# RMS factor of the feed-forward block multiplied into h (VectorE and GpSimd) instead of into the gate and silu results, on 8 cores

## The chip, the cores and the metric

One Trainium2 chip, 8 cores. All run the same program on their own 2048 tokens (half of one of four sequences); they exchange nothing. The metric is the device time of the slowest core, in microseconds (us). T is 512 tokens; a core works in two passes (p = 0, 1) of 1024 tokens, each of two tiles (t = 0, 1).

## The reference

```python
def rmsnorm(x, g):
    x32 = x.astype(jnp.float32)
    y = x32 * lax.rsqrt(jnp.mean(x32 * x32, axis=-1, keepdims=True) + EPS)
    return (y * g.astype(jnp.float32)).astype(x.dtype)

def swiglu(h, w_gate, w_up, w_down):
    return (jax.nn.silu(h @ w_gate) * (h @ w_up)) @ w_down

# D = 2048, D_FF = 5632, 4 batches of 4096 tokens, one layer
h = rmsnorm(x, norm_mix_g)        # pooling mixer | spatial gating
x = x + concat([y_pool, y_sgu]) @ w_out
h = rmsnorm(x, norm_xattn_g)      # 4 heads, 256 memory tokens
x = x + memory_cross_attention(h, rmsnorm(mem, norm_mem_g), w_q, w_k, w_v, w_o)
h = rmsnorm(x, norm_ffn_g)
x = x + swiglu(h, w_gate, w_up, w_down)
return rmsnorm(x, final_norm_g)
```

## The kernel before

Activations lie with channels on the 128 partitions and tokens along the row: `xR[:, t, c, :]` is the residual, f32, chunk c of 16, tile t; `hT[:, t, c, :]` is h in bf16, what the matmuls of a block read. Weights come as panels of 1 MB (bf16 in SBUF) through four slots `wsl`. GpSimd issues their loads in one fixed order (`panel_plan`), each after its slot's last reader is done (`closed`); SyncE issues the loads and stores of x, y and of the "folds". TensorE, VectorE and ScalarE each run a program written out by hand, in order, with semaphores between them; PSUM has eight banks that are taken in rotation (`Banks`), and a bank is taken again when its old result is evicted.

A pass goes: values of the gating unit, projections `a` and `u`, `wo` (output projection), 16 score blocks (`SCORES`, the loop `for n, (hf, blk)`), values times Wo (`pv`, panels `vwo` 0 to 3, of 16 output chunks in groups of four), then the feed-forward block. In pass 0 the keys, values and two folded weight products (Wq with the keys, values with Wo) are made on the way: `KV_AFTER` says after which stage how many of these 32 steps stand. Steps 24 to 31 (`fv`, L549, weight panels `w_o`) each make one half of a `vwo` panel, which goes by a ring `xst` of two places to memory and is read back by GpSimd's queue (L446); a `vwo` load waits for the stores of its two steps.

In `pv`, each output (t, oc) is 8 matmuls of 128x512. VectorE evicts it with an addition into `xR` (L1218). ScalarE then writes `hT` = xR times the norm's gain (`to_h`, L798) and the square (L794), and VectorE adds the squares up (`add_square`, L1002). The order is panel by panel, in each t = 0 and then t = 1. TensorE sums the squares over the partitions by a matmul with ones (`stat`, L497), and ScalarE makes `rstd` = 1/rms from it by Ln and Exp (`rstd_of`, L804, L807). Since h has no 1/rms in it yet, gate and up start at once and the two `stat` stand behind the first and second gate outputs. The factor comes in later: VectorE multiplies the gate's bank by `rstd` into `sgt` (L1241), ScalarE takes silu in place (L957), VectorE multiplies by `rstd` again (L1246) and then by the up bank into `hid` (L1252). The block has three groups of 16, 16 and 12 panels' halves (`FF_GROUPS`), each with its down projection (L760).

At the end of a pass `to_y` (L1010) makes y on VectorE; of the last tile of pass 1, GpSimd makes four of 16 chunks (L469).

Of the kernel before, what the change touches and what calls it, by code (L numbers as in the profile page):

```python
# [14 lines left out]
KC = 16  # L15
T = 512
# [12 lines left out]

G_MIX, G_XATTN, G_MEM, G_FFN, G_FINAL, G_PSCALE, G_SGU = 0, 16, 32, 48, 64, 80, 88  # L30
# [8 lines left out]
            ("sc", 10): 1, ("sc", 11): 1, ("sc", 13): 1, ("sc", 14): 1, ("pv", 0): 2, ("pv", 1): 2}  # L39
# [120 lines left out]
def _program(known):  # L160
# [31 lines left out]
    with ExitStack() as es:  # L192
# [14 lines left out]
        rstd = [sb(f"rstd{i}", [128, T], F32) for i in range(2)]  # L207
# [6 lines left out]
        pnorm = [sb(f"pnorm{i}", [128, 2, NMEM], BF16) for i in range(2)]  # L214
# [81 lines left out]
        soft_dve = signal("soft_dve")  # L296
        banks = Banks(known.get("banks"))
# [45 lines left out]
        def sp_prog(sp):  # L343
# [73 lines left out]
        def pool_prog(gp):  # L417
# [15 lines left out]

            load_x(0, 0, 2)
            for j, what in enumerate(PANELS):
                s = SLOT[j]
                if j >= NSLOT:
                    gp.wait_ge(*summed.at("panel", BEFORE[j]))
                    gp.wait_ge(*w_land[s].at(BEFORE[j]))
                if what[0] == "wqk":  # L440
                    for st in range(16 + 4 * what[1] + 2 * what[2], 18 + 4 * what[1] + 2 * what[2]):
                        gp.wait_ge(*fold_place(st)[1].at(st))
                if what[0] == "vwo":
                    for st in range(24 + 2 * what[1], 26 + 2 * what[1]):
                        gp.wait_ge(*fold_place(st)[1].at(st))
                    gp.dma_start(out=wsl[s][:, :].rearrange("p (j n) -> p j n", j=2),  # L446
                                 in_=vwo_d[2 * what[1]:2 * what[1] + 2, :, :, :].rearrange("j p k n -> p j (k n)")
                                 ).then_inc(*w_land[s].tick(j))
                    continue
                src, n = source(what)  # L450
                gp.dma_start(out=wsl[s][:, 0:n], in_=src).then_inc(*w_land[s].tick(j))  # L451
                if j == 0:
                    load_x(0, 2, 4)
                elif j == 1:
                    load_x(0, 4, 8)
                elif j == 3:
                    load_x(1, 0, 8)
                    for i in range(2):
                        gp.dma_start(out=memT[:, 8 * i:8 * i + 8, :], in_=mem[:, 8 * i:8 * i + 8, :]
                                     ).then_inc(*mem_land[i].tick())  # L460
                    gp.dma_start(out=wsT[:], in_=wsT_d.rearrange("p (h t) -> p h t", h=8)).then_inc(*C_WST.tick())
                    gp.dma_start(out=bbc[:], in_=bbc_d.rearrange("p (h t) -> p h t", h=8)).then_inc(*C_BBC.tick())
                    gp.dma_start(out=poolw[:], in_=pool_w.rearrange("g (ic p) d -> p g ic d", p=128)
                                 ).then_inc(*C_POOLW.tick())
                    gp.dma_start(out=identb[:], in_=ident_d[:, :]).then_inc(*C_IDB.tick())
            gp.wait_ge(*rstd_done.at("fin", 1, 1))
            for c in range(KC - Y_POOL, KC):
                gp.wait_ge(*y_gain.at(c))
                gp.tensor_tensor(out=xR[:, 1, c, :], in0=xR[:, 1, c, :], in1=rstd[1][:], op=ALU.mult  # L469
                                 ).then_inc(*y_pool.tick(c))  # L470


        def pe_prog(pe):
# [133 lines left out]
            for p in range(NPASS):  # L607
# [105 lines left out]
                for i in range(4):  # L713
                    w, j = panel(p, "vwo", i)
                    w = w[:, :].rearrange("p (j k n) -> p j k n", j=2, k=8)
                    landed(j)
                    for t in range(2):
                        for oc in range(4 * i, 4 * i + 4):
                            b = bank("pv", p, t, oc)
                            if i == 0 and oc == 0:  # L720
                                for hf in range(2):
                                    pe.wait_ge(*dve_out.at("pt", p, hf, 4 * t + 3))
                            for k in range(8):
                                m = pe.matmul(ps[:, b, :], lhsT=w[:, (oc % 4) // 2, k, (oc % 2) * 128:(oc % 2 + 1) * 128],  # L724
                                              rhs=pT[:, k, t * T:(t + 1) * T], start=(k == 0), stop=(k == 7))
                            m.then_inc(*summed.tick("pv", p, t, oc))
                            if (t, oc) == (0, 0):
                                turn(14)
                            if (t, oc) == (0, 2):
                                turn(15)  # L730
                    close(j)
                    kv(p, "pv", i)
# [42 lines left out]
        def act_prog(act):  # L775
# [65 lines left out]
            for p in range(NPASS):  # L841
# [100 lines left out]
                for i in range(4):  # L942
                    for t in range(2):
                        for oc in range(4 * i, 4 * i + 4):
                            act.wait_ge(*dve_out.at("pv", p, t, oc))
                            to_h("ffn", G_FFN, p, t, oc, xR[:, t, oc, :])
                            square(xR[:, t, oc, :], T, "ffn", p, t, oc)
                    kv(p, "pv", i)
                rstd_of("ffn", p, 0)
# [40 lines left out]
        def dve_prog(dve):  # L990
# [72 lines left out]
            for p in range(NPASS):  # L1063
# [150 lines left out]
                order = [(t, oc) for i in range(4) for t in range(2) for oc in range(4 * i, 4 * i + 4)]  # L1214
                for nn, (t, oc) in enumerate(order):
# [10 lines left out]
                    if nn % 8 == 7:  # L1226
                        kv(p, "pv", nn // 8)
                add_square(T, "ffn", p, 1, KC - 1)
                nth = 0
                for gi, (f0, nf) in enumerate(FF_GROUPS):  # L1230
                    for i, t in tile_order(nf // 2, 0):
                        if gi == 0 and i == 0:
                            dve.wait_ge(*rstd_done.at("ffn", p, t))
                        for cc in range(2):
                            j = f0 + 2 * i + cc
                            dve.wait_ge(*summed.at("gate", p, t, j))
                            if nth + cc >= 2:
                                dve.wait_ge(*dve_out.at("upn", p, nth + cc - 2))
                            elif p > 0:
                                dve.wait_ge(*dve_out.at("upn", p - 1, 86 + nth + cc))  # L1240
                            dve.tensor_tensor(out=sgt[cc][:], in0=psum("gate", p, t, j), in1=rstd[t][:], op=ALU.mult  # L1241
                                              ).then_inc(*dve_out.tick("gate", p, t, j))
                        for cc in range(2):
                            j = f0 + 2 * i + cc
                            dve.wait_ge(*act_out.at("silu", p, t, j))
                            dve.tensor_tensor(out=sgt[cc][:], in0=sgt[cc][:], in1=rstd[t][:], op=ALU.mult  # L1246
                                              ).then_inc(*dve_out.tick("silu_r", p, t, j))
                        for cc in range(2):
                            j = f0 + 2 * i + cc
                            dve.wait_ge(*dve_out.at("silu_r", p, t, j))  # L1250
# [121 lines left out]
```

## Time and profile before

| | |
|---|---|
| runs shown | 2826.24 and 2977.82 us, median 2902.03 us |
| profiled execution | 2835.46 us |
| its span, slowest core | 2833.9 us |
| spans of the cores | 2816.9 to 2833.9 us |
| TensorE busy | 2769.4 us, 98% |
| VectorE, ScalarE, GpSimd busy | 1033.9, 548.2, 139.5 us |

The profile is of one execution, on core 4. The time beside the span, 2835.46 - 2833.9 = 1.6 us, is what lies before the first and behind the last instruction.

### The profile page before, as it was taken

The numbers are of one execution on the slowest core, as the hardware profiler recorded it, in microseconds if no ns is written. First come the engines' busy times: TensorE is split into PE (matmuls) and PEld (weight loads), VectorE is DVE, ScalarE is ACT, GpSimd is POOL, SyncE is SP. The second block draws the span as 40 slices with busy tenths as digits, with TensorE's granted clock in tenths as the row PEclk, the third lists the DMA queues.
The fourth block names the chain that finished last, engine by engine and source line by source line (L and its number), as shares of the span: only waits on it lengthen the run. The fifth ranks groups of instructions, "written<-read, shape, count | busy, mean of one in ns | idle before, by whom it ended". The sixth has DMA issues, their size and how long they took to land.

```text
span 2833.9 us, 36526 instructions; the slowest of 8 cores (2816.9 to 2833.9 us)
## 1 busy us (share of the span) xinstructions
PE 2769.4 (98%) x13596; PEld 1315.5 (46%) x13596; DVE 1033.9 (36%) x1649; ACT 548.2 (19%) x1040; POOL 139.5 (5%) x254
## 2 busy tenths in 40 slices
PE   6999899999999999999999999999999999999996
PEld 3565455544444444444444444444444444444443
DVE  4644333632222333122254653362222222212236
ACT  4301234610000111000153023560000000000012
POOL 2000000000000000000000000000000000000001
PEclk9999999999999999999999999999999999999998
DMA  9899976843444545443479345134444434444343
GB/s 233 135 149 166 185 175 164 189 86 67 82 77 80 120 104 127 75 75 66 83 163 226 73 94 160 51 84 77 73 89 76 75 66 84 76 77 78 68 77 132
DMA packets 63868, 306.96 MB, mean 108 GB/s; under 512 B 7248, under 2 KB 8400, under 8 KB 37584
## 3 DMA queue, kind: packets, MB, share of 16 engines
q0 software_dynamic: 37344, 242.53, 46.5%
q1 hardware_dynamic: 26352, 62.09, 6.8%
q8 instruction: 113, 1.85, 0.3%
q14 instruction: 59, 0.48, 0.1%
HBM read 492.58 MB, written 26.74 MB: 183 GB/s over the span
## 4 chain that ended last, share of the span: by engine, by line
PE 93%; DMA 4%; DVE 1%; issue 0%; POOL 0%; ACT 0%; DVEq 0%; ACTq 0%; POOLq 0%; SPq 0%
PE ps L570 57%; PE ps L760 21%; PE ps L701 4%; PE ps L591 3%; PE ps L724 3%; DMA xst<-x 2%; PE ps L521 1%; DMA wsl<-w_v 1%; PE ps L549 1%; DMA wsl<-w_u 1%; PE ps L537 1%; DVE xT L1010 1%; PE ps L497 0%; PE ps L561 0%; DMA wsl<-vwo_s 0%
## 5 line engine op out<-in xcount | busy, mean ns | idle before, releaser
L570 PE MATMUL ps<-hT,wsl 128*128 128x512 bf16 x6656 | 1441.5, 379 | 0.0
L570 PEld LDWEIGHTS ps<-hT,wsl 128*128 128x128 bf16 x6656 | 650.8, 98 | 784.5 <-issue 3.4
L760 PE MATMUL ps<-ym,wsl 128*128 128x512 bf16 x2816 | 609.2, 379 | 0.0
L760 PEld LDWEIGHTS ps<-ym,wsl 128*128 128x128 bf16 x2816 | 275.5, 98 | 332.7 <-issue 1.1
L957 ACT ACTIVATE sgt<-sgt 128x512 f32<-128x512 f32 x176 | 110.6, 630 | 1379.8 <-DVE sgt L1241 1379.8
L1241 DVE TENSOR_TENSOR sgt<-ps,rstd 128x512 f32<-128x512 f32 x176 | 121.8, 692 | 469.9 <-PE ps L570 464.0
L1266 DVE TENSOR_TENSOR xT<-ps,xT 128x512 f32<-128x512 f32 x192 | 132.8, 692 | 436.5 <-PE ps L760 436.5
L1252 DVE TENSOR_TENSOR ym<-ps,sgt 128x512 bf16<-128x512 f32 x176 | 121.7, 692 | 341.1 <-PE ps L570 341.1
L570 PE MATMUL ps<-ym,wsl 128*128 128x512 bf16 x1024 | 224.0, 381 | 7.3 <-DVE xT L1177 7.3
L1002 DVE TENSOR_TENSOR sqacc<-sqacc,sq 128x512 f32<-128x512 f32 (+1 forms) x255 | 170.3, 668 | 10.0 <-ACT sq L794 4.9
L570 PEld LDWEIGHTS ps<-ym,wsl 128*128 128x128 bf16 x1024 | 100.5, 98 | 128.8 <-issue 10.6
L794 ACT ACTIVATE sq<-xT 128x512 f32<-128x512 f32 x210 | 130.1, 620 | 116.9 <-DVE xT L1266 95.9
L798 ACT ACTIVATE hT<-xT,gv_sb 128x512 bf16<-128x512 f32 x128 | 92.4, 722 | 208.7 <-DVE xT L1177 171.1
L591 PE MATMUL ps<-wsl,hT 128*128 128x512 bf16 x512 | 115.1, 387 | 15.9 <-DMA wsl<-w_v 15.9
L1246 DVE TENSOR_TENSOR sgt<-sgt,rstd 128x512 f32<-128x512 f32 x176 | 120.8, 687 | 27.0 <-ACT sgt L957 27.0
L701 PE MATMUL ps<-wsl,hT 128*128 128x512 bf16 x512 | 115.7, 379 | 0.0
L724 PE MATMUL ps<-ym,wsl 128*128 128x512 bf16 x512 | 112.0, 379 | 0.5 <-DMA wsl<-vwo_s 0.5
L1177 DVE TENSOR_TENSOR xT<-ps,xst 128x512 f32<-128x512 f32 x64 | 44.3, 691 | 156.3 <-PE ps L570 120.7
L591 PEld LDWEIGHTS ps<-wsl,hT 128*128 128x128 bf16 x512 | 50.8, 100 | 79.4 <-issue 22.3
L724 PEld LDWEIGHTS ps<-ym,wsl 128*128 128x128 bf16 x512 | 49.8, 98 | 59.4 <-issue 0.9
L701 PEld LDWEIGHTS ps<-wsl,hT 128*128 128x128 bf16 x512 | 49.2, 98 | 53.5
L451 POOL DMA_DIRECT2D wsl<-w_gate x44 | 23.3, 530 | 794.6 <-PE ps L570 629.7
(114 smaller groups left out, 1054.4 us busy)
## 6 DMA issues: line engine op xcount, KB each, us to landing
wsl<-w_gate POOLq DMA_DIRECT2D x44, 1024.0 KB, 10.0
wsl<-w_up POOLq DMA_DIRECT2D x44, 1024.0 KB, 9.4
xst<-x SPq DMA_DIRECT2D x128, 256.0 KB, 5.4
wsl<-w_down POOLq DMA_DIRECT2D x32, 1024.0 KB, 8.0
wsl<-w_out POOLq DMA_DIRECT2D x16, 1024.0 KB, 9.9
y<-xT SPq DMA_DIRECT2D x32, 512.0 KB, 10.4
wsl<-w_down POOLq DMA_DIRECT2D x16, 768.0 KB, 7.2
xT<-x POOLq DMA_DIRECT2D x16, 512.0 KB, 33.6
```

Source lines behind the costliest of these rows:

```text
L570: m = pe.matmul(ps[:, b, :], lhsT=w[:, k, cc * 128:(cc + 1) * 128], rhs=src[:, k, :], start=(k == 0), stop=(k == KC - 1))
L591: m = pe.matmul(ps[:, banks.bank["v", p, vp, blk], :], lhsT=hT[:, t, k, (blk % 4) * 128:(blk % 4 + 1) * 128], rhs=w[:, kk, :], start=(k == ...
L701: m = pe.matmul(ps[:, b, :], lhsT=hT[:, t, k, (blk % 4) * 128:(blk % 4 + 1) * 128], rhs=w[:, :].rearrange("p (k n) -> p k n", k=8)[:, k % ...
L724: m = pe.matmul(ps[:, b, :], lhsT=w[:, (oc % 4) // 2, k, (oc % 2) * 128:(oc % 2 + 1) * 128], rhs=pT[:, k, t * T:(t + 1) * T], start=(k == ...
L760: m = pe.matmul(ps[:, b, :], lhsT=w[:, k * PW + cc * 128:k * PW + (cc + 1) * 128], rhs=hid[t][:, k, :], start=(k == 0), stop=(k == nf - 1))
L794: act.activation(out=dst, in_=src, func=AF.Square).then_inc(*squared.tick(what, *key))
L957: act.activation(out=sgt[nth % 2][:], in_=sgt[nth % 2][:], func=AF.Silu).then_inc(*act_out.tick("silu", p, t, j))
L1002: dve.tensor_tensor(out=sqacc[t][:, 0:n], in0=sqacc[t][:, 0:n], in1=sq[sq_no[0] % 2][:, 0:n], op=ALU.add).then_inc(*sq_added.tick(what, *key))
L1241: dve.tensor_tensor(out=sgt[cc][:], in0=psum("gate", p, t, j), in1=rstd[t][:], op=ALU.mult).then_inc(*dve_out.tick("gate", p, t, j))
L1246: dve.tensor_tensor(out=sgt[cc][:], in0=sgt[cc][:], in1=rstd[t][:], op=ALU.mult).then_inc(*dve_out.tick("silu_r", p, t, j))
L1252: dve.tensor_tensor(out=hid[t][:, 2 * i + cc, :], in0=psum("up", p, t, j), in1=sgt[cc][:], op=ALU.mult).then_inc(*dve_out.tick("up", p, t, j))
L1266: dve.tensor_tensor(out=xR[:, t, oc, :], in0=psum("dn", p, gi, t, oc), in1=xR[:, t, oc, :], op=ALU.add).then_inc(*dve_out.tick("dn", p, gi ...
```

## The change

- h is normalised before gate and up read it. Of tile 0, VectorE makes chunks 0 to 6 in one operation each (xR times gain times `rstd`, `scalar_tensor_tensor`, as in `to_y`), and GpSimd chunks 7 to 15; of tile 1, VectorE makes 0 to 12 and GpSimd 13 to 15 (`BY_POOL`). For GpSimd's chunks ScalarE first writes xR times gain, f32, into one of four places of `xst` (`gain`), and GpSimd multiplies that by `rstd` into `hT`.
- In `pv` the order of the work is tile by tile instead (`PV`): pass 1 makes all of t = 0 and then all of t = 1, pass 0 has one panel of t = 1 in between. The `stat` of tile 0 moves to the third output of what is left (`pv_tail`); that of tile 1 stands behind the first gate output.
- Silu reads the gate's bank and writes `sgt`; both multiplications by `rstd` (L1241, L1246) go.
- Of the 8 `fv` steps of pass 0, six now stand after score blocks 9 to 14 and two in `pv`; before it was four (10, 11, 13, 14) and four.
- GpSimd's multiplications stand in its queue between the loads of gate and up panels; the staging of x for pass 1 on SyncE waits for the last one of pass 0, as it writes `xst` too. Some small tensors change their place in SBUF.

```diff
+BY_POOL = [list(range(7, 16)), [13, 14, 15]]
...
-            ("sc", 10): 1, ("sc", 11): 1, ("sc", 13): 1, ("sc", 14): 1, ("pv", 0): 2, ("pv", 1): 2}
+            ("sc", 9): 1, ("sc", 10): 1, ("sc", 11): 1, ("sc", 12): 1, ("sc", 13): 1, ("sc", 14): 1, ("pv", 0): 2}
...
+PV = [[(0, 0), (1, 0), (0, 1), (2, 0), (3, 0), (1, 1), (2, 1), (3, 1)],
+      [(0, 0), (1, 0), (2, 0), (3, 0), (0, 1), (1, 1), (2, 1), (3, 1)]]
...
+def pv_tail(p):
+
+    order = pv_outputs(p)
+    return order[order.index((0, KC - 1)) + 1:]
...
+            sp.wait_ge(*pool_normed.at(0, 1, KC - 1))
             for n in range(32, 96):
                 stage(n)
...
+            def normalise(p, t, c):
+
+                gp.wait_ge(*gained.at(p, t, c))
+                gp.wait_ge(*rstd_done.at("ffn", p, t))
+                gp.tensor_tensor(out=hT[:, t, c, :], in0=xst[gains[0] % 4], in1=rstd[t], op=ALU.mult
+                                 ).then_inc(*pool_normed.tick(p, t, c))
...
+                if what == ("gate", 0):
+                    for c in BY_POOL[0][0:3]:
+                        normalise(p, 0, c)
+                elif what == ("up", 0):
+                    for c in BY_POOL[0][3:6]:
+                        normalise(p, 0, c)
+                elif what == ("gate", 1):
+                    for c in BY_POOL[0][6:]:
+                        normalise(p, 0, c)
+                elif what == ("up", 1):
+                    for c in BY_POOL[1]:
+                        normalise(p, 1, c)
...
+                        if (t, oc) == pv_tail(p)[2]:
+                            stat("ffn", p, 0)
...
                                 if gi == 0 and name == "gate" and cc == 0 and i == 0:
-                                    ready = lambda k: scaled.at("ffn", p, t, k)
+                                    ready = lambda k: h_normed(p, t, k)
                                 over_chunks(w, hT[:, t], p, t, cc, ready, name, p, t, f0 + 2 * i + cc)
-                                if (gi, i, t, name) == (0, 0, 0, "gate"):
-                                    stat("ffn", p, cc)
+                                if (gi, i, t, name, cc) == (0, 0, 0, "gate", 0):
+                                    stat("ffn", p, 1)
...
+                            if nn == 2:
+                                rstd_of("ffn", p, 0)
+                            if 3 <= nn < 3 + len(BY_POOL[0]):
+                                gain(0, BY_POOL[0][nn - 3])
...
+                for c in BY_POOL[1]:
+                    gain(1, c)
                 rstd_of("ffn", p, 1)
...
-                            act.activation(out=sgt[nth % 2][:], in_=sgt[nth % 2][:], func=AF.Silu
-                                           ).then_inc(*act_out.tick("silu", p, t, j))
+                            act.activation(out=sgt[nth % 2][:], in_=psum("gate", p, t, j), func=AF.Silu
+                                           ).then_inc(*act_out.tick("gate", p, t, j))
...
+                def normalise(t, c):
+
+                    if c == 0:
+                        dve.wait_ge(*rstd_done.at("ffn", p, t))
+                    dve.scalar_tensor_tensor(out=hT[:, t, c, :], in0=xR[:, t, c, :], scalar=gv[:, G_FFN + c:G_FFN + c + 1],
+                                             in1=rstd[t], op0=ALU.mult, op1=ALU.mult).then_inc(*normed.tick(p, t, c))
...
+                    if (t, oc) in tail and tail.index((t, oc)) in range(5, len(tail), 2) and early:
+                        normalise(0, early.pop(0))
                 add_square(T, "ffn", p, 1, KC - 1)
+                for c in early:
+                    normalise(0, c)
...
+                            if (gi, i, t) == (0, 0, 0):
+                                for _ in range(9 if cc == 0 else 4):
+                                    normalise(1, late.pop(0))
```

## Rows read from the trace of the kernel before

**Rows 1.** The page, busy time of each engine
```profile
PE 2769.4 (98%) x13596; PEld 1315.5 (46%) x13596; DVE 1033.9 (36%) x1649; ACT 548.2 (19%) x1040; POOL 139.5 (5%) x254
```
**Rows 2.** TensorE's waits, whole span: us in total, times, longest
```profile
PE ps L591 <- DMA wsl<-w_v: 15.9, 3, 8.8
...
PE ps L687 <- ACT pnorm L922: 2.8, 2, 1.5
PE ps L549 <- DVE ym L1193: 1.2, 2, 0.6
PE ps L724 <- DMA wsl<-vwo_s: 0.5, 1, 0.5
```
**Rows 3.** The chain in order of time, start of the first feed-forward block
```profile
568.97 3.45 PE ps L570 x16
572.42 0.86 PE ps L497 x2
573.28 3.45 PE ps L570 x16
576.73 0.86 PE ps L497 x2
577.59 214.11 PE ps L570 x992
```
**Rows 4.** Groups by line and form: busy us, mean ns, idle before
```profile
L1241 DVE TENSOR_TENSOR sgt<-ps,rstd 128x512 f32<-128x512 f32 x176 | 121.8, 692 | 469.9 <-PE ps L570 464.0 <-ACT rstd L807 5.9
...
L1246 DVE TENSOR_TENSOR sgt<-sgt,rstd 128x512 f32<-128x512 f32 x176 | 120.8, 687 | 27.0 <-ACT sgt L957 27.0
...
L957 ACT ACTIVATE sgt<-sgt 128x512 f32<-128x512 f32 x176 | 110.6, 630 | 1379.8 <-DVE sgt L1241 1379.8
```
**Rows 5.** VectorE, last two outputs of `pv`, pass 0
```profile
567.42 0.69 DVE L1218 TENSOR_TENSOR xT<-ps,xT 128x512 f32<-128x512 f32 x1 [0.44 <-PE ps L724]
568.03 0.68 DVE L1002 TENSOR_TENSOR sqacc<-sqacc,sq 128x512 f32<-128x512 f32 x1
569.14 0.69 DVE L1218 TENSOR_TENSOR xT<-ps,xT 128x512 f32<-128x512 f32 x1 [0.44 <-PE ps L724]
```
**Rows 6.** ScalarE, last output of `pv` and the factors, pass 0
```profile
569.93 0.72 ACT L798 ACTIVATE hT<-xT,gv_sb 128x512 bf16<-128x512 f32 x1 [0.49 <-DVE xT L1218]
570.56 0.61 ACT L794 ACTIVATE sq<-xT 128x512 f32<-128x512 f32 x1
573.38 0.69 ACT L804 ACTIVATE rstd<-ps,eps_sb 128x512 f32<-128x512 f32 x1 [2.21 <-PE ps L497]
574.16 0.63 ACT L807 ACTIVATE rstd<-rstd 128x512 f32<-128x512 f32 x1
```
**Rows 7.** Line L1010 at 1486 to 1515 us, and at 2818 to 2825 us: ns min/median/max
```profile
L1010 DVE SCALAR_TENSOR_TENSOR xT<-xT,gv_sb,rstd x28: 743/744/745, 1486.7 to 1506.8; 128x512 f32<-128x512 f32 x28
...
L1010 DVE SCALAR_TENSOR_TENSOR xT<-xT,gv_sb,rstd x5: 739/1745/1748, 2817.9 to 2824.6; 128x512 f32<-128x512 f32 x5
```
**Rows 8.** GpSimd's multiplications, line L469: ns min/median/max
```profile
L469 POOL TENSOR_TENSOR xT<-xT,rstd x4: 1698/1705/1762, 2817.3 to 2822.4; 128x512 f32<-128x512 f32 x4
```
**Rows 9.** Windows of 2 us around two stalls: busy, PEclk, DMA share, GB/s
```profile
226.00:228.00 2.00, 0.00 (x0) 0.00 (x0) 0.41 (x2) 0.00 (x0) 0.53 (x1) 1.00 0.96 176
228.00:230.00 2.00, 1.59 (x16) 1.62 (x17) 0.89 (x2) 0.00 (x0) 0.00 (x0) 0.57 1.12 195
230.00:232.00 2.00, 2.00 (x9) 0.79 (x8) 1.84 (x3) 0.00 (x0) 0.00 (x0) 0.57 1.01 171
232.00:234.00 2.00, 2.00 (x11) 0.94 (x10) 0.00 (x0) 0.00 (x0) 0.00 (x0) 1.00 0.97 172
498.00:500.00 2.00, 0.74 (x4) 0.13 (x2) 0.95 (x4) 1.92 (x7) 0.00 (x0) 1.00 1.15 227
```
**Rows 10.** TensorE and GpSimd around score blocks 9 and 10, pass 0
```profile
459.32 3.62 PE L701 MATMUL ps<-wsl,hT 128*128 128x512 bf16 x16
462.77 0.39 PE L687 MATMUL ps<-identb,pnorm 128*128 128x128 bf16 x4
463.02 3.65 PE L549 MATMUL ps<-wsl,ym 128*128 128x256 bf16 x32
...
452.52 1.09 POOL L451 DMA_DIRECT2D wsl<-w_o  x2 [6.83 <-PE ps L687]
```
**Rows 11.** Issue to landing of the two loads at 452.5 us
```profile
DMA to landing us min/median/max: 9.8/11.8/13.7
```
**Rows 12.** Stores of the `fv` steps, 467 to 550 us: issue to landing
```profile
DMA to landing us min/median/max: 2.8/9.9/12.5
```

More of the change, by code:

```diff
@@ L205, in _program @@
         sqacc = [sb(f"sqacc{i}", [128, T], F32) for i in range(2)]
-        rstd = [sb(f"rstd{i}", [128, T], F32) for i in range(2)]
+        rstd = [sb(f"rstd{i}", [128, T], F32)[:, :] for i in range(2)]
+        pnorm = [sb(f"pnorm{i}", [128, 2, NMEM], BF16) for i in range(2)]
+        wsT = sb("wsT_sb", [128, 8, 128], BF16)[:, :, :]
+        bbc = sb("bbc_sb", [128, 8, 128], F32)[:, :, :]
+        poolw = sb("poolw", [128, 4, 2, 256], BF16)[:, :, :, :]
         rmix = [sb(f"rmix{i}", [128, T], F32) for i in range(2)]
@@ L296, in _program @@
         soft_dve = signal("soft_dve")
+        gained = signal("gained")
+        normed = signal("normed")
+        pool_normed = signal("pool_normed")
         banks = Banks(known.get("banks"))
@@ L468, in pool_prog @@
                 gp.wait_ge(*y_gain.at(c))
-                gp.tensor_tensor(out=xR[:, 1, c, :], in0=xR[:, 1, c, :], in1=rstd[1][:], op=ALU.mult
+                gp.tensor_tensor(out=xR[:, 1, c, :], in0=xR[:, 1, c, :], in1=rstd[1], op=ALU.mult
                                  ).then_inc(*y_pool.tick(c))
@@ L712, in pe_prog @@
                     kv(p, "sc", n)
-                for i in range(4):
+                for i, t in PV[p]:
                     w, j = panel(p, "vwo", i)
                     w = w[:, :].rearrange("p (j k n) -> p j k n", j=2, k=8)
[L716 to L732, printed above, removed]
+                    if t == 0:
+                        landed(j)
+                    for oc in range(4 * i, 4 * i + 4):
+                        b = bank("pv", p, t, oc)
+                        if i == 0 and oc == 0:
+                            for hf in range(2):
+                                pe.wait_ge(*dve_out.at("pt", p, hf, 4 * t + 3))
+                        for k in range(8):
+                            m = pe.matmul(ps[:, b, :], lhsT=w[:, (oc % 4) // 2, k, (oc % 2) * 128:(oc % 2 + 1) * 128],
+                                          rhs=pT[:, k, t * T:(t + 1) * T], start=(k == 0), stop=(k == 7))
+                        m.then_inc(*summed.tick("pv", p, t, oc))
+                        if (t, oc) == (0, 0):
+                            turn(14)
+                        if (t, oc) == (0, 2):
+                            turn(15)
+                        if (t, oc) == pv_tail(p)[2]:
+                            stat("ffn", p, 0)
+                    if t == 1:
+                        close(j)
+                    else:
+                        kv(p, "pv", i)
                 for gi, (f0, nf) in enumerate(FF_GROUPS):
@@ L941, in act_prog, with gain @@
                 p_norm(15)
[L942 to L949, printed above, removed]
+                gains = [12 * p]
+                def gain(t, c):
+                    if gains[0] % 12 == 0:
+                        act.wait_ge(*dve_out.at("wo", p, 1, KC - 1))
+                        for b in range(2 if p == 0 else 0):
+                            act.wait_ge(*ring_stored[b].at(30 + (b + 1) % 2))
+                    if gains[0] % 12 >= 4:
+                        act.wait_ge(*pool_normed.at("buffer", gains[0] - 4))
+                    act.activation(out=xst[gains[0] % 4], in_=xR[:, t, c, :], func=AF.Copy,
+                                   scale=gv[:, G_FFN + c:G_FFN + c + 1]).then_inc(*gained.tick(p, t, c))
+                    gains[0] += 1
+                tail = pv_tail(p)
+                for i, t in PV[p]:
+                    for oc in range(4 * i, 4 * i + 4):
+                        act.wait_ge(*dve_out.at("pv", p, t, oc))
+                        square(xR[:, t, oc, :], T, "ffn", p, t, oc)
+                        if (t, oc) in tail:
+                            nn = tail.index((t, oc))
+                            if nn == 2:
+                                rstd_of("ffn", p, 0)
+                            if 3 <= nn < 3 + len(BY_POOL[0]):
+                                gain(0, BY_POOL[0][nn - 3])
+                    if t == 0:
+                        kv(p, "pv", i)
+                for c in BY_POOL[1]:
+                    gain(1, c)
                 rstd_of("ffn", p, 1)
@@ L1213, in dve_prog @@
                 p_turned(13)
-                order = [(t, oc) for i in range(4) for t in range(2) for oc in range(4 * i, 4 * i + 4)]
+                def normalise(t, c):
[3 more added lines that the diff above has]
+                                             in1=rstd[t], op0=ALU.mult, op1=ALU.mult).then_inc(*normed.tick(p, t, c))
+                order = pv_outputs(p)
+                tail = pv_tail(p)
+                by_dve = [[c for c in range(KC) if c not in BY_POOL[t]] for t in range(2)]
+                early = list(by_dve[0])
                 for nn, (t, oc) in enumerate(order):
@@ L1231, in dve_prog @@
                     for i, t in tile_order(nf // 2, 0):
-                        if gi == 0 and i == 0:
-                            dve.wait_ge(*rstd_done.at("ffn", p, t))
                         for cc in range(2):
                             j = f0 + 2 * i + cc
[L1236 to L1250, printed above, removed]
+                            if (gi, i, t) == (0, 0, 0):
+                                for _ in range(9 if cc == 0 else 4):
+                                    normalise(1, late.pop(0))
+                            dve.wait_ge(*act_out.at("gate", p, t, j))
                             dve.wait_ge(*summed.at("up", p, t, j))
```

31 lines of the change are left out of this document (19 added, 12 removed).

## The prediction

> **What bounds the kernel now.** I read the busy line first [rows 1]: TensorE works 98% of the span, VectorE 36%, ScalarE 19%. Next, TensorE's waits [rows 2]: the longest stand at the start, on the first weight panels, and none of the list stands in the feed-forward block. The chain confirms it: 992 matmuls of gate and up follow each other for 214.11 us without a break, 0.216 us each [rows 3]. So VectorE's and ScalarE's work there is covered, and the question is only whether the change opens gaps in front of TensorE at the places it touches: the score blocks of pass 0, `pv`, and the start of gate in each pass.
>
> **What is removed.** L1241 and L1246, 176 times 0.692 and 176 times 0.687 us, 242.7 us of VectorE [rows 4]. Their cover is TensorE's unbroken row [rows 3], so they are worth 0. Silu from the bank keeps its 176 operations; 0 as well. If the cover were not there, VectorE's 242.7 us would be the most to be had.
>
> **The new wait, tile 0.** Before, the first gate output needs only xR times gain. After, it needs `rstd`, then 16 normalised chunks. Count u in us from the end of the last output of t = 0. An output is 1.73 us (8 times 0.216), a `stat` 0.86 [rows 3]. The third output ends at 5.2, `stat` at 6.1, Ln and Exp (0.69 and 0.63, [rows 6]) give `rstd` at about 8.1. ScalarE's first gain, behind the eviction (0.69) and square (0.61) of the fourth output, ends at 9.9. So GpSimd starts at 10.0. In pass 0 the tail has 12 outputs and gate could start at 21.6; in pass 1 it has 16 and gate could start at 28.5. A gate output without a wait takes 3.45, so it would end at 25.05 and 31.95.
>
> VectorE then has, per output, an eviction and an addition of squares, 0.61 apart [rows 5], and a normalisation for every second output, 0.744 [rows 7]: 2 x 1.3 + 0.74 = 3.3 to 3.5 against TensorE's 3.45 for two outputs. It just keeps pace, if nothing disturbs it. Behind the last output come an eviction, two additions and, in pass 0, three of the seven normalisations (four were early), in pass 1 two around the last addition. Laid out row by row this ends at 26.1 and 32.0. TensorE, which takes the chunks in order, has nine more matmuls behind chunk 6 (2.1 with the semaphore): ends at 28.2 and 34.1. So even undisturbed the gap is 3.2 and 2.2 us.
>
> It is disturbed. While GpSimd multiplies (1.705 us each, [rows 8]), the same VectorE operation takes 1.745 instead of 0.744 us [rows 7]: each GpSimd multiplication costs VectorE 1.0 us at its side. No row shows GpSimd's multiplication alone, or an eviction (one operand in PSUM) beside it. Bounds: nine multiplications cost VectorE 0 (if they all fall beside evictions and idle time) to 9 x 1.0 us; nothing is gained from contention, so not below 0. Laying both queues out from 10.0 on, with gains 1.7 us apart, about five of the nine hit an addition or normalisation in pass 0 and four in pass 1, where four more outputs give it air after GpSimd is done. Terms: 3.2 + 5.0 = 8.2 and 2.2 + 4.0 = 6.2 us, together 14.4; bounds 5.4 and 23.4.
>
> The SBUF page of the Trainium skill (SBUF — State Buffer, "Who interferes with whom") speaks against this split: a VectorE instruction with two SBUF operands contends with a GpSimd instruction that reads SBUF, and the pair of ports is an exclusive lock, while one with a single SBUF operand doesn't contend. The trace agrees for the first half, by 1.745 against 0.744 us; the second half, evictions, no row shows. By the rule the evictions stay at 0.69, as taken; without it the term goes towards 23.4.
>
> **Tile 1.** Its `stat` stands behind the first gate output, so with G the end of that output `rstd` comes at G + 0.86 + 0.1 + 0.69 + 0.1 + 0.63 = G + 2.35. VectorE makes nine chunks, three or four of them beside GpSimd's three: 3.5 x 1.745 + 5.5 x 0.744 = 10.2, then one product for `hid` (0.65), then four more chunks, 3.0: chunk 12 at G + 16.2. TensorE gets to tile 1 at G + 0.86 + 3 x 3.45 = G + 11.2 and would end its first output at G + 14.65; with four matmuls behind chunk 12 it ends at G + 17.1. That is 2.4 us a pass, 4.8 together. Bounds 0 (no contention: chunk 12 at G + 13.6, just in time) and 10 (contention over the whole stretch). Next late would be the product for `hid`, but eight banks cover that.
>
> **The clock.** After the gap at 226 us (0.24 + 2.00 + 0.41 = 2.65 long) the granted clock stood at 0.57, near the lower of its two levels (1.2 of 2.4 GHz), for 4 us; after the gap of 1.3 us at 499 it stayed at 1.00 [rows 9]. 4 x 0.43 = 1.7 us behind each long gap. I charge it for three, the two gates of tile 0 and the score blocks' gap below: 5.1; tile 1's gaps of 2.4, in pieces, I leave out. Bounds 0 and five times, 8.5.
>
> **The score blocks, pass 0.** The first two `fv` panels are issued at 452.5, when the first score panels close, and land 9.8 and 13.7 us later [rows 10, 11], the first at 462.3. Before, it is needed at 463.02; after, one block earlier, at 459.35: a gap of 2.9. Two `fv` steps in a row cost 0.6 at each second one (two such, [rows 2]); with six in a row it is five, three more: 1.8. Each panel then has 11.4 us from the closing of its slot to its use (two blocks of 3.67 and a step of 4.1), against landings of 9.8 to 13.7: I take 1 us for all, bounds 0 and 4 x 2.3 = 9. In `pv` step 7's panel and `vwo` 1 are now loaded together, needed 11 and 15 us after block 15, with 9.8 to 13.7 apiece: 1.3 us, bounds 0 and 4; the 0.5 us wait [rows 2] goes. The last `vwo` waits for stores that take up to 12.5 us [rows 12], but has 28 us. Sum 2.9 + 1.8 + 1 + 1.3 - 0.5 = 6.5; bounds 2.4 and 17.
>
> **Moved and covered, at 0.** ScalarE's 32 `to_h` a pass become 12 gains and lie beside TensorE. GpSimd's panel issues (0.5 us each) stand behind multiplications by up to 6 us; up 0 is issued near u = 15.5 and needed at 38 in pass 0, so 22 us against some 10 for a load. SyncE's staging of x for pass 1 starts some 50 us later and is first read in the second group, behind the 214 us of the first [rows 3].
>
> **Sum.** 14.4 + 4.8 + 5.1 + 6.5 = 30.8 us. The profiled execution is 2835.46 (span 2833.9 and 1.6 around it): 2866.3 us, 1.1% more. That stands 36 below the median of the runs shown, 2902.03, which is itself 66.6 above the profiled execution, with runs of 2826.24 and 2977.82.
>
> **Rivals.** *A, contention is nearly free*: GpSimd's multiplication alone is short and falls beside evictions. For it: the price of 1.0 us at VectorE's side, not 1.7. Against: VectorE has no slack in the tail. Then 5.4, 0 for tile 1, 0 to 3.4 for the clock and 2.4 to 6.5: 8 to 15 us, about 2847. *B, the loads of the score blocks bind*: each panel waits for its slot, two slots serve six steps and stores share the engines. For it: the 13.7 us landing beside 11.4 us. Against: single loads near 10. It adds 10 to 17 - 6.5 + 3.4 = 14: 2876 to 2890. *C, slower by over 2%*: the clock doesn't come back in 4 us. TensorE is fed one matmul per 0.7 to 1.7 us at the end of each tile's wait, not left idle; if it stays at 0.57 behind each of five gaps, each us costs 0.43. It decides from 57 us in all, 26 more than the sum: 26 / (5 x 0.43) = 12 us more at the low level behind every gap, beside the 4 shown [rows 9]. With that and bound costs, 2893 to 2918. *D, the change gives nothing and costs nothing, or gains*: `rstd` and all chunks in time, 2835 or a little under; it would need VectorE to be faster than its rows. A gain over 2% would need gaps of TensorE in gate and up, and there are none [rows 3].
>
> **How the numbers follow.** Forecast 0.5 (2850 to 2876), A 0.22, B 0.12, C 0.09, D 0.07. Two per cent, 57 us, is about what a measurement tells from no change: slower by more 0.11 (C, and the upper end of B), faster by more 0.02, within it 0.87. The range: low 2838, the undisturbed gaps alone less the spread between the two nearer times (2835.46 and 2826.24); high, all bounds together 23.4 + 10 + 8.5 + 17 = 59, that is 2894. If the time is taken as the median of runs as far apart as the ones shown, it lies 66.6 above the profiled one: 2866.3 + 66.6 = 2933, so the range goes to 2933.
>
> **What would show it.** Right: in TensorE's waits, new rows of L570 on VectorE's normalisation (largest 5 to 9 us, in each pass) and L549 on `w_o`, about 3 us; normalisations with durations of both 0.74 and 1.75; GpSimd's nine ending before VectorE's seventh; gate and up after that unbroken at 0.216. Wrong: the gate waits on GpSimd's chunks last; evictions at 1.7 beside GpSimd; a clock under 1.00 far into gate; other stages that change their length.

## The result, and the profile after

The changed kernel is slower by 1.2%: ratio of its time to the kernel before's 1.0122, 95% interval 1.0107 to 1.0137. Its median is 2865.53 us. Of the kernel before's eight runs four took 2826 to 2832 us and four 2978 to 3220, so that its median, 2904.98, lies where no run does; in the recorded runs such long times go with cores of one or both dies at a lower granted clock, and the ratio leaves them out on both sides. Profile against profile: 2865.53 and 2835.46 us, 30.1 apart; mean span of the eight cores 2855.5 and 2824.7 us.

The page's busy line, to hold against [rows 1]: VectorE has 191 us less, ScalarE 30 less, and TensorE 11 more for the same 13596 matmuls.

```profile
PE 2780.5 (97%) x13596; PEld 1318.8 (46%) x13596; DVE 842.6 (29%) x1337; ACT 518.3 (18%) x1000; POOL 177.0 (6%) x278
```

TensorE's waits over the span, on the slowest core, to hold against [rows 2] (us in total, times, longest). Two lines are new, L616 on VectorE's normalisation (L1293) and L595 on the panels `w_o`, and they are the two places of the change:

```profile
PE ps L637 <- DMA wsl<-w_v: 15.4, 2, 9.2
PE ps L616 <- DVE hT L1293: 15.1, 12, 4.3
PE ps L595 <- DMA wsl<-w_o: 11.6, 5, 4.1
...
PE ps L595 <- DVE ym L1267: 1.2, 2, 0.6
```

TensorE through the first gate output of pass 0 (start, us, count; in brackets the wait and what ended it): two matmuls, then three waits for one normalised chunk each, of which the 4.29 us one is the largest, with a single matmul behind each of the first two and 12 matmuls in 5.75 us behind the third. Then come the `stat` (L543), the outputs behind it, and a short wait in tile 1.

```profile
577.70 0.59 PE L616 MATMUL ps<-hT,wsl 128*128 128x512 bf16 x2
579.99 0.38 PE L616 MATMUL ps<-hT,wsl 128*128 128x512 bf16 x1 [1.69 <-DVE hT L1293]
584.66 0.58 PE L616 MATMUL ps<-hT,wsl 128*128 128x512 bf16 x1 [4.29 <-DVE hT L1293]
587.00 5.75 PE L616 MATMUL ps<-hT,wsl 128*128 128x512 bf16 x12 [1.76 <-DVE hT L1293]
592.54 1.22 PE L543 MATMUL ps<-sqacc,onesf 128*128 128x512 f32 x2
593.60 12.74 PE L616 MATMUL ps<-hT,wsl 128*128 128x512 bf16 x58
606.63 0.38 PE L616 MATMUL ps<-hT,wsl 128*128 128x512 bf16 x1 [0.29 <-DVE hT L1293]
```

In pass 1 the first gate output begins at 1917.23 with four matmuls, and waits less:

```profile
1920.76 0.58 PE L616 MATMUL ps<-hT,wsl 128*128 128x512 bf16 x1 [2.50 <-DVE hT L1293]
1923.82 0.58 PE L616 MATMUL ps<-hT,wsl 128*128 128x512 bf16 x1 [2.48 <-DVE hT L1293]
1925.09 3.51 PE L616 MATMUL ps<-hT,wsl 128*128 128x512 bf16 x10 [0.68 <-DVE hT L1293]
1928.44 1.02 PE L543 MATMUL ps<-sqacc,onesf 128*128 128x512 f32 x2
```

VectorE in the same stretch. Evictions (L1303), which read one operand from PSUM and one from SBUF, stay at 0.68. Additions of squares (L1076) take 0.68 to 1.78 us and normalisations (L1293) 0.74 to 1.76; both read two 128x512 operands from SBUF:

```profile
577.49 0.68 DVE L1076 TENSOR_TENSOR sqacc<-sqacc,sq 128x512 f32<-128x512 f32 x1
578.09 1.75 DVE L1293 SCALAR_TENSOR_TENSOR hT<-xT,gv_sb,rstd 128x512 bf16<-128x512 f32 x1
579.76 0.68 DVE L1303 TENSOR_TENSOR xT<-ps,xT 128x512 f32<-128x512 f32 x1
...
582.21 1.64 DVE L1076 TENSOR_TENSOR sqacc<-sqacc,sq 128x512 f32<-128x512 f32 x1
583.77 0.74 DVE L1293 SCALAR_TENSOR_TENSOR hT<-xT,gv_sb,rstd 128x512 bf16<-128x512 f32 x1
584.43 1.75 DVE L1076 TENSOR_TENSOR sqacc<-sqacc,sq 128x512 f32<-128x512 f32 x1
586.11 2.07 DVE L1293 SCALAR_TENSOR_TENSOR hT<-xT,gv_sb,rstd 128x512 bf16<-128x512 f32 x3
```

GpSimd beside it. At 568.24 a multiplication and an eviction start together, and the eviction takes its 0.68; the addition behind it, at 568.86, takes 1.20. The addition that starts at 582.21 ends 0.55 us after the multiplication that began at 582.04 and ran to 583.30; GpSimd, first that time, takes 1.26. From 583.88 on it takes 1.76, where VectorE's normalisation of 583.77 was first:

```profile
568.24 1.27 POOL L462 TENSOR_TENSOR hT<-xst,rstd 128x512 bf16<-128x512 f32 x1 [0.46 <-ACT xst L1002]
568.26 0.68 DVE L1303 TENSOR_TENSOR xT<-ps,xT 128x512 f32<-128x512 f32 x1
568.86 1.20 DVE L1076 TENSOR_TENSOR sqacc<-sqacc,sq 128x512 f32<-128x512 f32 x1
...
582.04 1.26 POOL L462 TENSOR_TENSOR hT<-xst,rstd 128x512 bf16<-128x512 f32 x1 [0.91 <-ACT xst L1002]
583.88 1.76 POOL L462 TENSOR_TENSOR hT<-xst,rstd 128x512 bf16<-128x512 f32 x1 [0.58 <-ACT xst L1002]
```

And the granted clock in windows of 2 us (columns as in [rows 9]; the first number behind the bracket of GpSimd is PEclk): it falls inside the wait and is back at 1.00 some 6 us after TensorE has unbroken work again at 587.00.

```profile
580.00:582.00 2.00, 0.36 (x1) 0.05 (x1) 2.00 (x3) 1.24 (x2) 1.13 (x1) 1.00 0.38 41
582.00:584.00 2.00, 0.00 (x0) 0.00 (x0) 2.00 (x3) 1.57 (x3) 1.39 (x2) 0.67 0.90 152
584.00:586.00 2.00, 0.58 (x1) 0.10 (x1) 2.00 (x2) 1.51 (x3) 2.00 (x2) 0.50 0.99 201
...
590.00:592.00 2.00, 2.00 (x6) 0.72 (x5) 0.00 (x0) 0.00 (x0) 0.00 (x0) 0.50 1.14 238
592.00:594.00 2.00, 2.00 (x6) 0.96 (x5) 0.00 (x0) 0.14 (x1) 0.00 (x0) 0.77 0.27 57
594.00:596.00 2.00, 2.00 (x11) 0.91 (x10) 0.63 (x1) 1.89 (x3) 0.58 (x1) 1.00 0.00 0
```

Where the time went. The table has, from the profiles, the length of three stretches of each pass, mean of the eight cores: from the first score matmul to the first of `pv`, from there to the first of gate, from there to the first of the first down projection. The cores of the kernel before agree to 0.02 us within a column of pass 1. In the changed kernel the scores and `pv` columns of pass 0 spread by 5 us each over the cores, the gate columns by 1.3 and 1.5. Each row is one profiled execution. One `stat`, 0.86 us, moved from gate to `pv`.

| us | scores, p0 | pv, p0 | gate to down, p0 | scores, p1 | pv, p1 | gate to down, p1 | sum over before |
|---|---|---|---|---|---|---|---|
| before | 86.03 | 71.65 | 222.73 | 60.39 | 57.20 | 222.73 | |
| changed | 100.17 | 68.70 | 234.31 | 60.13 | 58.06 | 231.80 | 32.4 |
| e1 order alone | 101.11 | 67.51 | 222.73 | 60.39 | 57.20 | 222.73 | 10.9 |
| e3 all on VectorE | 100.43 | 67.40 | 231.26 | 60.38 | 58.07 | 229.98 | 26.8 |
| e4 late chunks last | 101.85 | 67.52 | 231.53 | 60.12 | 58.06 | 229.02 | 27.4 |
| e5 GpSimd writes only | 100.07 | 68.88 | 226.64 | 60.12 | 58.06 | 225.74 | 18.8 |
| e6 five on GpSimd | 99.93 | 67.98 | 232.07 | 60.38 | 58.06 | 229.91 | 27.6 |
| e7 loads in place | 86.01 | 74.89 | 232.59 | 60.44 | 58.01 | 229.99 | 21.2 |

The changed kernel's 32.4 us are 10.3 of panels (14.14 - 2.95, less the moved 0.86), 12.4 of the gate in pass 0 (11.58 + 0.86), 9.9 in pass 1 (9.07 + 0.86), and -0.3 at the scores of pass 1. From the first down projection of pass 0 to the first score of pass 1 both kernels take 986.5 us. The mean spans differ by 30.8 and not 32.4, as the part ahead of the first score matmul, where the cores of the kernel before differ among themselves by 15 us, is 2.1 shorter, and the end 0.5 longer.

### The profile page after: what moved, and what is told of

The parts are those of the page before. It is cut to its first block, busy times and chain, and to the rows that moved or that the text cites. A ratio compares the mean times of both kernels' runs of the same rounds, so it can differ in the third digit from the quotient of the medians.

```text
span 2864.0 us, 35913 instructions; the slowest of 8 cores (2846.1 to 2864.0 us)
## 1 busy us (share of the span) xinstructions
PE 2780.5 (97%) x13596; PEld 1318.8 (46%) x13596; DVE 842.6 (29%) x1337; ACT 518.3 (18%) x1000; POOL 177.0 (6%) x278
## 4 chain that ended last, share of the span: by engine, by line
PE 90%; DMA 6%; DVE 2%; issue 1%; ACT 0%; POOL 0%; DVEq 0%; POOLq 0%; ACTq 0%; SPq 0%
PE ps L616 55%; PE ps L810 21%; PE ps L637 3%; PE ps L747 3%; PE ps L770 3%; DMA xst<-x 3%; DMA wsl<-w_o 2%; PE ps L567 2%; DMA wsl<-w_v 1%; PE ps L595 1%; DVE hT L1293 1%; DVE xT L1084 1%; DVE sqacc L1076 1%; PE ps L583 0%; DMA wsl<-w_u 0%
## 5 line engine op out<-in xcount | busy, mean ns | idle before, releaser
L616 PE MATMUL ps<-hT,wsl 128*128 128x512 bf16 x6656 | 1447.8, 380 | 15.3 <-DVE hT L1293 15.1
L616 PEld LDWEIGHTS ps<-hT,wsl 128*128 128x128 bf16 x6656 | 651.5, 98 | 804.7 <-issue 27.2
L1031 ACT ACTIVATE sgt<-ps 128x512 f32<-128x512 f32 x176 | 105.1, 597 | 1393.4 <-PE ps L616 1393.1
L616 PE MATMUL ps<-ym,wsl 128*128 128x512 bf16 x1024 | 223.8, 381 | 2.2 <-DVE xT L1251 2.2
L1076 DVE TENSOR_TENSOR sqacc<-sqacc,sq 128x512 f32<-128x512 f32 (+1 forms) x255 | 178.5, 701 | 9.1 <-ACT sq L844 4.3
L616 PEld LDWEIGHTS ps<-ym,wsl 128*128 128x128 bf16 x1024 | 100.5, 98 | 123.4 <-issue 4.9
L637 PE MATMUL ps<-wsl,hT 128*128 128x512 bf16 x512 | 115.7, 389 | 15.4 <-DMA wsl<-w_v 15.4
L848 ACT ACTIVATE hT<-xT,gv_sb 128x512 bf16<-128x512 f32 x64 | 46.2, 722 | 166.0 <-DVE xT L1251 166.0
L484 POOL DMA_DIRECT2D wsl<-w_down x48 | 25.4, 528 | 613.5 <-PE ps L616 319.1
L567 PE MATMUL ps<-xT,wsl 128*128 128x256 bf16 x512 | 57.0, 273 | 0.0
```

What stands on the lines that cost most here:

```text
L567: m = pe.matmul(ps[:, b, 0:NMEM], lhsT=w[:, k, cc * 128:(cc + 1) * 128], rhs=hmT[:, k, :], start=(k == 0), stop=(k == KC - 1))
L616: m = pe.matmul(ps[:, b, :], lhsT=w[:, k, cc * 128:(cc + 1) * 128], rhs=src[:, k, :], start=(k == 0), stop=(k == KC - 1))
L637: m = pe.matmul(ps[:, banks.bank["v", p, vp, blk], :], lhsT=hT[:, t, k, (blk % 4) * 128:(blk % 4 + 1) * 128], rhs=w[:, kk, :], start=(k == ...
L1031: act.activation(out=sgt[nth % 2][:], in_=psum("gate", p, t, j), func=AF.Silu).then_inc(*act_out.tick("gate", p, t, j))
L1076: dve.tensor_tensor(out=sqacc[t][:, 0:n], in0=sqacc[t][:, 0:n], in1=sq[sq_no[0] % 2][:, 0:n], op=ALU.add).then_inc(*sq_added.tick(what, *key))
```

## The experiments

**e1, the order and the fv steps alone**, in the kernel before: `KV_AFTER` and `PV` of the changed kernel, and `pv` looped over `PV[p]` on the three engines; h is not normalised.

```diff
-            ("sc", 10): 1, ("sc", 11): 1, ("sc", 13): 1, ("sc", 14): 1, ("pv", 0): 2, ("pv", 1): 2}
+            ("sc", 9): 1, ("sc", 10): 1, ("sc", 11): 1, ("sc", 12): 1, ("sc", 13): 1, ("sc", 14): 1, ("pv", 0): 2}
...
-                for i in range(4):
+                for i, t in PV[p]:
```

> The kernel before with only the new order of the values-times-Wo tiles and the new places of the fv steps; h is not normalised, so no new wait stands at gate. Theory L (the fv panels' loads cost 15 us, of the changed kernel's 34): 12 to 18 us over the kernel before, ratio 1.004 to 1.006, with TensorE waits on w_o near 11 us. Rival (what the stage lost there is the difference between two cores; the real price is the 6.5 of the prediction): 5 to 8 us, 1.002 to 1.003. A theory that the tile order itself costs would show waits in pv that are not for panels.

Ratio 1.0028, interval 0.9986 to 1.0070, too wide to decide; the stretches do. They are 10.9 us longer in pass 0 and 0.00 in pass 1, where the order is new too and no fv step stands: the tile order costs nothing there, and in pass 0 the waits are on the panels. 10.9 us lies between the two expectations and near the 10.3 of the changed kernel. The waits in the stretch, on the slowest core (8.1 us on `w_o` where 11 was expected):

```profile
PE ps L556 <- DMA wsl<-w_o: 8.1, 4, 3.3
PE ps L556 <- DVE ym L1202: 1.5, 3, 0.6
PE ps L694 <- ACT pnorm L931: 1.5, 1, 1.5
```

**e2, the fv steps back at their old places** in the changed kernel.

```diff
-            ("sc", 9): 1, ("sc", 10): 1, ("sc", 11): 1, ("sc", 12): 1, ("sc", 13): 1, ("sc", 14): 1, ("pv", 0): 2}
+            ("sc", 10): 1, ("sc", 11): 1, ("sc", 13): 1, ("sc", 14): 1, ("pv", 0): 2, ("pv", 1): 2}
```

> The changed kernel with the fv steps back at their old places (four after score blocks, four in pv). Theory L: the waits on w_o (11.6 us) and the clock behind them (3 to 4) go, and the last vwo panel is late by 0 to 8 us instead, as its two steps are made one panel later: 20 to 28 us over the kernel before, ratio 1.007 to 1.010. Rival: nothing changes (1.012), because the waits only move to the vwo panels.

No ratio came of it. It is read on cores 0 to 3 (granted clock 0.990 to 0.992; cores 4 and 5 had 0.969): the scores are back at 86.0 us, `pv` is 78.9 (6.4 over before, without the `stat`), gate 234.6, and the sum of both passes is 29.1 over before, 3.2 better than the changed kernel on the same cores and just outside the 20 to 28. The wait moved, but not to `vwo`: with the four outputs of panel 0 at t = 1 no longer between them, the pairs of fv steps in `pv` wait for their own panels. On core 0:

```profile
PE ps L616 <- DVE hT L1293: 9.1, 7, 4.3
PE ps L595 <- DMA wsl<-w_o: 4.8, 2, 2.5
```

**e3, all chunks on VectorE**, GpSimd and the gains left out of it; of tile 1 twelve chunks, not nine, then stand ahead of VectorE's first product for `hid`.

```diff
-BY_POOL = [list(range(7, 16)), [13, 14, 15]]
+BY_POOL = [[], []]
...
-                                for _ in range(9 if cc == 0 else 4):
+                                for _ in range(12 if cc == 0 else 4):
```

> The changed kernel with all 16 chunks of both tiles normalised on VectorE, none on GpSimd, no gains on ScalarE. Theory P (the port lock costs VectorE about what GpSimd's share saves it): nine more normalisations at 0.66 each, 6 us, against 5 to 6 us of contention that goes: gate starts within 2 us of the changed kernel's in each pass, ratio 1.011 to 1.013, all normalisations at 0.74. Rival A (contention is cheap, GpSimd's share is a true saving): 6 us more in each pass, 1.016. Rival B (contention is the whole price of the gate wait): 6 us less in each pass, 1.008.

Ratio 1.0081 (1.0052 to 1.0110), rival B's value, with an interval that reaches to theory P. By the stretches, gate is 3.05 and 1.82 us shorter than in the changed kernel, 4.9 in all: between P (within 2 us in each pass) and B (6 us less in each). VectorE does 24 more normalisations, all at 0.74, and is still done earlier: the share given to GpSimd costs more than it saves.

```profile
L1292 DVE SCALAR_TENSOR_TENSOR hT<-xT,gv_sb,rstd x64: 741/744/752, 565.9 to 1935.2; 128x512 bf16<-128x512 f32 x64
```

**e4, late chunks last** in TensorE's first gate output.

```diff
+                if ready is not None and key[0] == "gate" and t == 0:
+                    ks = [0, 1, 2, 3] + list(range(7, 16)) + [4, 5, 6]
```

> The changed kernel, with TensorE taking chunks 4, 5 and 6 of tile 0 last in the first gate output (the sum is the same). Theory: nine matmuls, 2 us at the full clock and 3.9 at half, no longer stand behind VectorE's last chunk, so the first gate output ends 2 to 4 us earlier in each pass, 4 to 8 in all: ratio 1.0095 to 1.011. Rival (GpSimd's chunk 15 ends last, or the clock drops all the same): under 2 us in all, 1.0115 to 1.0125.

Ratio 1.0106 (1.0086 to 1.0126). Gate is 2.78 us shorter in each pass, 5.6 in all, within the 4 to 8 expected. The nine matmuls of chunks 7 to 15 now run while VectorE makes chunks 4 to 6, and nothing waits behind chunk 3 any more:

```profile
583.15 5.30 PE L619 MATMUL ps<-hT,wsl 128*128 128x512 bf16 x13 [4.29 <-DVE hT L1296]
```

**e5, GpSimd writes and doesn't read.** GpSimd's chunks then hold 1.0 and no h.

```diff
-                gp.tensor_tensor(out=hT[:, t, c, :], in0=xst[gains[0] % 4], in1=rstd[t], op=ALU.mult
-                                 ).then_inc(*pool_normed.tick(p, t, c))
+                gp.memset(hT[:, t, c, :], 1.0).then_inc(*pool_normed.tick(p, t, c))
```

> The changed kernel with GpSimd's multiplications left out: in their place and with their waits it sets the chunk to 1.0, so it writes SBUF and reads none; chunks 7 to 15 of tile 0 and 13 to 15 of tile 1 are then no h at all. Read by the stretch from the first gate matmul to the first of the first down projection, mean of the cores: 222.7 us before, 234.3 and 231.8 in the changed kernel (pass 0, 1). Theory P (GpSimd's reads lock VectorE's two-operand operations): every addition of squares is 0.68 and every normalisation 0.74, the stretches fall to 227 to 229 and 225.5 to 227.5. Rival (the writes, or the waits themselves, are what costs): within 1.5 us of the changed kernel's.

226.6 and 225.7 us by the one profiled execution, no ratio; the first is just under the 227 to 229 expected, the second within its range. The reads cost 7.7 and 6.1 us of gate, 13.7 of the changed kernel's 32.4, and the rival (the writes or the waits) falls. With the `stat` counted in, 4.8 and 3.9 us are left, the price of needing a normalised h at all. Lines of VectorE and GpSimd (ns min/median/max), the first from 562 to 590 us: no addition or normalisation is long any more. The last line shows that the clock still fell behind these shorter waits, as ten matmuls took 3.82 us and not 2.16.

```profile
L1075 DVE TENSOR_TENSOR sqacc<-sqacc,sq x10: 681/681/684, 561.9 to 577.0; 128x512 f32<-128x512 f32 x10
L1292 DVE SCALAR_TENSOR_TENSOR hT<-xT,gv_sb,rstd x40: 741/746/752, 566.0 to 1925.3; 128x512 bf16<-128x512 f32 x40
...
L462 POOL MEMSET hT<- x24: 518/524/543, 563.6 to 1917.7; 128x512 bf16 x24
...
579.80 3.82 PE L615 MATMUL ps<-hT,wsl 128*128 128x512 bf16 x10 [0.29 <-DVE hT L1292]
```

This also takes away GpSimd's duration, 0.52 against 1.26 and more; but in the changed kernel the waits end on VectorE's chunks, not on GpSimd's.

**e6, five chunks on GpSimd**, eleven on VectorE (and the count of gains per pass with it).

```diff
-BY_POOL = [list(range(7, 16)), [13, 14, 15]]
+BY_POOL = [list(range(11, 16)), [13, 14, 15]]
```

> The changed kernel with five chunks of tile 0 on GpSimd (11 to 15) and eleven on VectorE, instead of nine and seven. With none on GpSimd the stretch from gate to down was 231.3 and 230.0 us, with nine 234.3 and 231.8. Theory P as a balance (a chunk on GpSimd costs VectorE more in lock than the 0.66 us it saves): between these two, 232 to 233.5 and 230.3 to 231.3. Rival (the first few on GpSimd fall beside evictions and are free, only the later ones cost): a minimum in between, under 231.0 and 229.5.

232.1 and 229.9 us, again one profiled execution and no ratio. In pass 0 it lies between none (231.3) and nine (234.3), as theory P has it; in pass 1 it is level with none (230.0), under P's range and not under the rival's 229.5: no minimum in between worth the name. In pass 1 the first five are about free; in pass 0 they cost 0.8 us, less than the 1.3 by which the cores differ.

**e7, loads in place**, on top of e3: the `fv` steps are back at their old places, and in pass 0 both tiles of panels 0 and 1 are made as before.

```diff
-PV = [[(0, 0), (1, 0), (0, 1), (2, 0), (3, 0), (1, 1), (2, 1), (3, 1)],
+PV = [[(0, 0), (0, 1), (1, 0), (1, 1), (2, 0), (3, 0), (2, 1), (3, 1)],
...
+            ("sc", 10): 1, ("sc", 11): 1, ("sc", 13): 1, ("sc", 14): 1, ("pv", 0): 2, ("pv", 1): 2}
```

> All chunks normalised on VectorE, the fv steps at the places that they had before, and pass 0's tiles in the order (0,0) (0,1) (1,0) (1,1) (2,0) (3,0) (2,1) (3,1), so that each of these panels has as long to load as before; the tail is 8 outputs instead of 12. Theory (the loads' price is avoidable, the wait for a normalised h isn't): score blocks and pv of pass 0 at 158 to 161 us against 157.7 before and 168.8 in the changed kernel; gate to down 231 to 234 and 230; in all 17 to 22 us over the kernel before, ratio 1.006 to 1.008, faster than the changed kernel and still slower than the kernel before. Rival (the shorter tail gives back what the loads save): ratio 1.009 or more.

Ratio 1.0080 (1.0060 to 1.0100), 21.2 us over before by stretches, all within the expected ranges: scores and `pv` at 160.9, gate at 232.6 and 230.0. It beats the changed kernel and not the kernel before: the loads' price falls from 10.3 to 2.4 us, and the gate's stays near e3's, 10.7 and 8.1 with the `stat`. On the slowest core:

```profile
PE ps L615 <- DVE hT L1292: 2.9, 2, 2.1
PE ps L594 <- DMA wsl<-w_o: 2.0, 1, 2.0
```

None of these versions beats the kernel before: there TensorE has no gap in gate and up [rows 3], and what the change frees lies beside it.

## Why the prediction was right or wrong

**The base.** This is the step that failed. The number, 2866.3 us, is close to the measured 2865.53, and yet "That stands 36 below the median of the runs shown" makes it point the wrong way: against the 2902.03 us given it is a gain of 1.2%, and the measured comparison is a loss of 1.2%. The two runs shown, 2826.24 and 2977.82, are one of each of the two groups in which the eight runs lie, and 2902.03 is their middle. The sum was made against 2835.46, in the lower group, and only against that did it say 1.1% more; the profiles then differ by 30.1 us where 30.8 was put. For the same reason the upper end, 66.6 added for the median, stood for nothing in the change. The chance for "within 2%", 0.87, fits.

**TensorE's cover.** Held. The 242.7 us of VectorE that go are worth 0: from the first down projection of pass 0 to the scores of pass 1 the time is 986.5 us in both kernels, and behind tile 1's waits gate and up run unbroken.

**The wait for tile 0, undisturbed.** Held: 3.2 and 2.2 with 1.7 for the clock each, 4.9 and 3.9, against 4.8 and 3.9 in e5. On e5's slowest core the first gate output took 5.2 and 4.1 us over its 3.46, of which some 1.6 in each pass is the clock.

**The contention.** The mechanism held, the count failed: "about five of the nine hit" in pass 0 and four in pass 1. The rows between 566 and 585 us show nine long operations for nine multiplications, 1.78, 1.20, 1.16, 1.76, 1.16, 1.75, 1.32, 1.64 and 1.75 us, together 7.3 above 0.68 or 0.74; in pass 1 eight, 6.1 above. Nearly every multiplication hits, but each costs 0.8 us, not 1.0, as part of it falls beside an eviction. On this core the first gate output takes from 577.70 to 592.54, 11.4 over its 3.46, in pass 1 7.75 over. Less the clock (2.3 and 1.35, below) the waits are 9.1 and 6.4 us against the 8.2 and 6.2 put. So the term came out nearly right by luck: too few hits at too high a price. That evictions stay at 0.68 is now a row. The rule of the SBUF page of the Trainium skill (SBUF — State Buffer, "Who interferes with whom") agrees with the trace in both halves, 0.68 us for every eviction and up to 1.78 for an addition, and e5 agrees with its word that a GpSimd instruction that only writes doesn't contend with a VectorE instruction that has two SBUF inputs (681 to 684 ns).

**Tile 1.** Over-sized: 2.4 us a pass. The last waited chunk's matmul starts at 607.95 instead of 606.56 (593.60 and 60 matmuls of 0.216), 1.4 late. The nine chunks took 9.19 us where 10.2 was put: back to back they start 0.66 apart, not 0.744, and thirteen times that difference is about the 1.0 us. The bound without contention was summed wrongly: 2.35 + 9 x 0.744 + 0.65 + 3.0 is G + 12.7, not G + 13.6; the term it bounds is 0 either way. Gate as a whole was put at 8.2 + 2.4 + 1.7 = 12.3 and 6.2 + 2.4 + 1.7 = 10.3, and measured 12.4 and 9.9: in pass 0 the waits of tile 0 and the clock were put too low and tile 1 too high, and they nearly cancel.

**The clock.** The fall was placed rightly, behind the gates of tile 0 and the first fv wait, and not behind tile 1's short waits. Its price per gap is of the size taken: the last ten matmuls of the first gate output took 4.42 us in pass 0 and 3.51 in pass 1 instead of 2.16, so 2.3 and 1.35 against 1.7. A fourth fall, in `pv`, was not charged.

**The loads.** Under-sized: 6.5 + 1.7 put, 10.3 measured as the mean of the cores, which lie between 6.3 and 15.4. The profiled core, with 11.6 us of waits on `w_o`, is the worst; the others have 4.5 to 9.9. Three of its five waits:

```profile
456.29 5.32 PE L595 MATMUL ps<-wsl,ym 128*128 128x256 bf16 x32 [3.90 <-DMA wsl<-w_o]
...
491.47 3.65 PE L595 MATMUL ps<-wsl,ym 128*128 128x256 bf16 x32 [2.07 <-DMA wsl<-w_o]
...
523.34 5.32 PE L595 MATMUL ps<-wsl,ym 128*128 128x256 bf16 x32 [4.09 <-DMA wsl<-w_o]
```

The first gap was put at 2.9 and is 3.9 (landings of 10.5 and 14.8 instead of the 9.8 and 13.7 of [rows 11]); "I take 1 us for all" is 0.95 + 0.60 + 2.07; the second panel in `pv` waits 4.09 instead of 1.3, and the clock falls there once more (5.32 us for a step of 3.65). The mis-sized term is the landing, taken from other places of the kernel before: the panels issued singly between 462 and 487 us land after 11.3 to 12.5 us, where such single ones took 9.6 to 11.5 before, and step 7's panel after 16.0. That more transfers run side by side there is likely and not shown by itself. Against it, the 0.6 gaps between two steps in a row were two and not five, since a panel's wait stood in their place.

**Chances.** The time lies in the forecast's own 2850 to 2876 (0.5). A (0.22) was right that GpSimd's multiplication alone is short, 1.26 us, and wrong that contention is nearly free. B (0.12) was right that the loads bind, but by 2.1 us more than put on the mean of the cores, of B's 14; its range doesn't follow from its terms either, as 10 to 17 - 6.5 + 3.4 is 6.9 to 13.9, which gives 2873 to 2880 and not 2876 to 2890. C (0.09) needed 12 us more of low clock per gap; the rows have some 2. The low end, 2838, comes out lower by the terms named: 2835.46 + 5.4 - 9.2 = 2831.6. Of the signs, the gate's largest waits were 4.3 and 2.5 us, under the 5 to 9 said; the others came, `w_o` with waits of up to 4.1 where about 3 was said.

## What to carry to other kernels

Work taken off an engine that lies beside a busy TensorE was worth nothing here, and a factor moved from the results to the operand turns a value needed late into one that is needed before the first matmul. Count what then stands between the last input and that matmul on each engine, one operation at a time. A share handed to GpSimd may be no share if it reads SBUF while VectorE works on two SBUF operands: here gate was 3.0 and 1.8 us shorter with VectorE alone. When weights stream through few slots, a step moved ahead takes that time from its panel: the first fv step, moved ahead by one score block of 3.67 us, waited 3.90. And before a sum is compared with a median, look whether runs lie near that median at all.

## What the runs showed of the hardware

A GpSimd multiplication of 128x512 took about 1.26 us where it came first and about 1.76 where VectorE was first; VectorE's two-operand operations took 0.68 or 0.74 and up to 1.86 beside it, its evictions from PSUM 0.68 throughout. GpSimd's memset of the same chunk, 0.52 us, lengthened none of them.
